# Tile 1's norm from its transposed copy, and the per-layer gate one block behind its block

### What does this kernel compute?

```python
h = rmsnorm(x, norm_g)
z = h @ w_in                      # 1024 -> xa | ga | xb | gb | ma | mb
ya = rg_lru(conv4(xa)) * silu(ga)
yb = multiscale_pool(xb) * silu(gb)
m = sigmoid(ma) * (ya @ w_proj_lru) + sigmoid(mb) * (yb @ w_proj_pool)
x = x + m @ w_out
gate = sigmoid(rmsnorm(x, ple_norm_g) @ w_ple_gate)
x = x + gate * (p @ w_ple_proj)
y = rmsnorm(x, final_g)
```

### What was edited?

Phase 1: tile 1's row-major loads and its row-wise scale are gone. ScalarE squares tile 1's transposed x (`x1`), VectorE adds the eight squares (`SUMS`), and a matmul with ones and Ln/Exp spread the scale as for tile 0. The eight `x1` loads are issued at steps 0 to 2, and tile 2's row loads at steps 3 to 6 instead of 4 to 7. The first projection of each tile waits for each normalised block by itself. Phase 2: the raw residual rows are copied to bfloat16 on ScalarE and transposed; `ple_norm_g` is multiplied into the gate weights, which ScalarE casts block by block from float32 stages; the row's scale becomes the scale operand of the gate's Tanh. The gate of block t-1 stands where that of block t-2 stood, and the final scaling on VectorE stands ahead of the gate's operations.

```diff
+SUMS = {2: ((0, 1, 0),), 3: ((2, 3, 0), (0, 4, 1)), 4: ((5, 6, 0), (0, 2, 3), (5, 7, 4), (0, 5, 6))}
...
-    for t in range(NU + 2):
+    for t in range(NU + 1):
         if t < NU:
             place["d0", t] = len(place)
             place["d1", t] = len(place)
-        if t >= 2:
+        if t >= 1:
             for name in ("g0", "e0", "g1", "e1"):
-                place[name, t - 2] = len(place)
+                place[name, t - 1] = len(place)
...
+                def load_pg(k):
+
+                    if k >= 2:
+                        e.wait_ge(a_wpg, k - 1)
+                    e.dma_start(out=stage[k % 2][:], in_=w_pg_d[:, k]).then_inc(d_st[k % 2], 16)
+
...
-                    if q < 6:
+                    if q < 5:
                         e.wait_ge(a_xs, q + 1)
-                    if q == 0:
-                        load_rows1(0, 1, xin[:], d_xin)
-                        load_rows1(1, 1, xalt, d_xalt)
-                    if q == 1:
-                        load_rows1(2, 2, x23, d_x23)
-                    if q in (1, 2, 3, 4):
-                        load_x1(2 * q - 2)
-                        load_x1(2 * q - 1)
-                    if 4 <= q < 8:
-                        load_rows(q - 4)
+                        for k in {0: (0, 1), 1: (2, 3, 4), 2: (5, 6, 7)}.get(q, ()):
+                            load_x1(k)
+                    if 3 <= q < 7:
+                        load_rows(q - 3)
...
+                    if q == NQ + GLAG - 1:
+                        filled1(e, "i", NQ - 1)
+                        load_pg(0)
+                        e.wait_ge(a_ss, 4 * NT - 8)
+                        load_pg(1)
                     if q == NQ + GLAG:
                         filled1(e, "ga", NQ - 1)
-                        e.wait_ge(d_scrw, 272)
+                        e.wait_ge(d_scrw, 144)
                         e.dma_start(out=w_out[:], in_=scr_wout).then_inc(d_wout, 16)
                         load_m(0)
                         load_x(0)
-                    if q == NQ + GLAG + 1:
+                    if q > NQ + GLAG and q - NQ - GLAG + 1 < 8:
+                        load_pg(q - NQ - GLAG + 1)
+                    if q == NQ + GLAG + 2:
+                        e.dma_start(out=w_pe[:], in_=scr_wpe).then_inc(d_wout, 16)
                         load_x(1)
-                        e.dma_start(out=w_pg[:], in_=scr_wpg).then_inc(d_wpg, 16)
-                    if q == NQ + GLAG + 2:
...
-                def rstd(src, dst, a_sem, a_n, p_sem, i, n):
+                def rstd(src, dst, a_sem, a_n, p_sem, i, n, w=1.0):
                     e.wait_ge(a_sem, a_n)
-                    e.tensor_scalar(out=dst, in0=src, scalar1=1.0 / D, scalar2=EPS, op0=ALU.mult,
+                    e.tensor_scalar(out=dst, in0=src, scalar1=w / D, scalar2=w * EPS, op0=ALU.mult,
...
                 for t in range(NU + 2):
                     if t < NU:
-                        rstd(stat2[:, 0, t:t + 1], stat2[:, 1, t:t + 1], a_s2, t + 1, p_r2, t, 1)
+                        rstd(stat2[:, 0, t:t + 1], stat2[:, 1, t:t + 1], a_s2, t + 1, p_r2, t, 1, 4.0)
                     if t >= 2:
                         rstd(stat2[:, 2, t - 2:t - 1], stat2[:, 3, t - 2:t - 1], a_s3, t - 1, p_r3, t - 2, 1)
                         if t + 1 < NU:
@@ -584,10 +577,12 @@
 
...
                             e.wait_ge(d_xa[s], 16)
-                        project("xa", q, w_f[:, XA + s], hT[j % 3], 8)
+                        if s == 0:
+                            project("xa", q, w_f[:, XA], hT[j % 3], 8, 8 * j)
+                        else:
+                            project("xa", q, w_f[:, XA + s], hT[j % 3], 8)
                     if q == 5:
                         bank, full = claim1(e, "rb", 1)
-                        e.wait_ge(v_s0, 11)
-                        e.matmul(bank[:], lhsT=ones[:], rhs=thb[:], start=True, stop=True).then_inc(full, 1)
+                        e.wait_ge(v_s1, 7)
+                        e.matmul(bank[:], lhsT=ones[:], rhs=sq1[0], start=True, stop=True).then_inc(full, 1)
                     r = q - 1
                     if 0 <= r < NQ:
...
-                    if t >= 2:
-                        i = t - 2
-                        b = i % 3
-                        if i == 0:
-                            e.wait_ge(d_wpg, 32)
-                        for h in range(2):
+                    for h in range(2):
+                        if t >= 1:
+                            i = t - 1
+                            b = i % 3
                             bank, full = claim2(e, "g%d" % h, i)
                             if h == 0:
                                 e.wait_ge(a_t2, i + 1)
+                                if i == 0:
+                                    e.wait_ge(a_wpg, 8)
                             for k in range(8):
-                                ins = e.matmul(bank[:], lhsT=x1nT[b][:, k, :], rhs=w_pg[:, k, h * 512:(h + 1) * 512],
+                                ins = e.matmul(bank[:], lhsT=x1T[b][:, k, :], rhs=w_pg[:, k, h * 512:(h + 1) * 512],
                                                start=(k == 0), stop=(k == 7))
                             ins.then_inc(full, 1)
                             bank, full = claim2(e, "e%d" % h, i)
...
-                        ins.then_inc(pe_t2, 1)
+                        if t < NU and h == (0 if t == NU - 1 else 1):
+                            e.wait_ge(a_x1, 2 * t + 2)
+                            if t >= 2:
+                                e.wait_ge(a_t2, t - 1)
+                            for k in range(8):
+                                ins = e.transpose(tp[t % 2][:, k, :], x1b[t % 3][:, k * 128:(k + 1) * 128], ident[:])
+                            ins.then_inc(pe_t2, 1)
 
             @block.scalar
             def _(e):
@@ -711,24 +699,35 @@
 
                     if i == 1 or i == 3:
                         src = xalt
...
+                def spread_rms(j):
+
+                    bank = filled1(e, "rb", j)
+                    if j == 1:
+                        e.wait_ge(v_h, 8)
+                    e.activation(out=rbc[:], in_=bank[:], func=AF.Ln, scale=1.0 / D, bias=col(EP)).then_inc(a_rb, 1)
+                    e.wait_ge(a_rb, 2 * j + 1)
+                    e.activation(out=rbc[:], in_=rbc[:], func=AF.Exp, scale=-0.5).then_inc(a_rb, 1)
+
...
+                    if NQ + GLAG <= q < NQ + GLAG + 8:
+                        k = q - NQ - GLAG
+                        if k == 0:
+                            filled1(e, "ga", NQ - 1)
+                        e.wait_ge(d_st[k % 2], 16 * (k // 2 + 1))
+                        e.activation(out=w_pg[:, k, :], in_=stage[k % 2][:], func=AF.Copy, scale=col(G2 + k)).then_inc(a_wpg, 1)
+                    for k in {1: (0, 1), 2: (2, 3, 4), 3: (5, 6, 7)}.get(q, ()):
+                        e.wait_ge(d_xc[k], 32)
+                        if k == 4:
+                            e.wait_ge(v_h, 8)
+                        e.activation(out=sq1[k], in_=x1[:, k, :], func=AF.Square).then_inc(a_s1, 1)
...
-                        i = t - 2
+                for t in range(NU + 1):
+                    if t < NU:
+                        if t >= 3:
+                            e.wait_ge(pe_t2, t - 2)
+                        for h in range(2):
+                            hs = slice(h * 512, (h + 1) * 512)
+                            e.wait_ge(v_x1, 2 * t + h + 1)
+                            e.activation(out=x1b[t % 3][:, hs], in_=xr[t % 5][:, hs], func=AF.Copy).then_inc(a_x1, 1)
+                    if 1 <= t <= NU:
+                        i = t - 1
+                        e.wait_ge(p_r2, 2 * i + 2)
                         for h in range(2):
                             bank = filled2(e, "g%d" % h, i)
                             if i >= 1:
                                 e.wait_ge(v_x2, 2 * (i - 1) + h + 1)
-                            e.activation(out=th[h][:], in_=bank[:], func=AF.Tanh, scale=0.5).then_inc(a_th, 1)
+                            e.activation(out=th[h][:], in_=bank[:], func=AF.Tanh, scale=stat2[:, 1, i:i + 1]).then_inc(a_th, 1)
+                            if h == 0 and t < NU:
+                                square_x1(t)
+                            if t < NU and h == (0 if t == NU - 1 else 1):
+                                transposed(t)
+                    if t == 0:
+                        square_x1(t)
+                        transposed(t)
                     if 1 <= t <= NU:
                         i = t - 1
-                        e.wait_ge(pe_t2, i + 1)
-                        if i >= 3:
-                            u = use2["g1", i - 3]
-                            e.wait_ge(full2[u % NB2], u // NB2 + 1)
-                        e.activation(out=x1nT[i % 3][:], in_=tp[i % 2][:], func=AF.Copy).then_inc(a_t2, 1)
-                    if t < NU:
-                        e.wait_ge(v_x1, 2 * t + 2)
-                        if t >= 3:
```

(119 more changed lines are left out.)

32 lines of the change are left out of this document (3 added, 29 removed).

### What does the profiler show before the change?

The page is one execution under the profiler, slowest core; times in us unless marked ns, Lnnn a source line. Parts: engine busy times, 40 slices in busy tenths (PEclk is TensorE's granted clock), DMA queues, the critical chain, the costliest instruction groups (busy, mean ns, idle before and its releaser), DMA issues.

```text
span 1132.0 us, 19199 instructions; the slowest of 8 cores (1120.9 to 1132.0 us)
## 1 busy us (share of the span) xinstructions
PE 1038.2 (92%) x4900; PEld 471.5 (42%) x4900; DVE 883.2 (78%) x1175; ACT 704.6 (62%) x1128; POOL 377.5 (33%) x656
## 2 busy tenths in 40 slices
PE   3746889999999899999999999999989999999993
PEld 0312333444444344444444444444434444444441
DVE  4659978989888788998888898778335777777774
ACT  3957866667777676776777767675214455555553
POOL 3524644323523332352333332232002333333331
PEclk9878998999999999999999999999999999999997
DMA  8965897436335533432542321112763555555541
GB/s 161 220 136 100 104 180 156 96 74 155 91 69 121 122 74 93 128 98 57 132 139 60 90 66 57 38 43 60 237 191 107 160 157 173 177 173 160 175 125 72
DMA packets 69516, 136.71 MB, mean 121 GB/s; under 512 B 7696, under 2 KB 29328, under 8 KB 69136
## 3 DMA queue, kind: packets, MB, share of 16 engines
q1 hardware_dynamic: 52096, 112.74, 33.3%
q0 software_dynamic: 15440, 21.11, 13.6%
q10 hardware_dynamic: 1872, 1.62, 0.8%
HBM read 128.23 MB, written 33.04 MB: 142 GB/s over the span
## 4 chain that ended last, share of the span: by engine, by line
PE 66%; DVE 12%; issue 8%; DMA 7%; ACT 4%; POOL 1%; DVEq 1%; SPq 0%; ACTq 0%; POOLq 0%
PE ps L591 45%; PE qs L676 8%; PE qs L689 7%; DMA xin<-x 5%; DVE bx L895 4%; DVE hT L884 3%; PE qs L696 2%; DMA wp<-scr_wp 1%; PE ps L628 1%; PE tp L705 1%; DVE th L1043 1%; PE ps L626 1%; ACT bx L778 1%; DMA x<-xT 1%; DVE bx L901 1%
## 5 line engine op out<-in xcount | busy, mean ns | idle before, releaser
L591 PE MATMUL ps<-hT,w_f_sb 128*128 128x512 bf16 x1528 | 369.6, 387 | 14.4 <-DVE hT L884 14.4
L895 DVE SCALAR_TENSOR_TENSOR bx<-xs,cst,bx 128x512 f32<-128x512 f32 x192 | 192.8, 1004 | 85.7 <-ACT bx L778 71.1
L591 PEld LDWEIGHTS ps<-hT,w_f_sb 128*128 128x128 bf16 x1528 | 151.7, 100 | 202.5 <-issue 31.1
L591 PE MATMUL ps<-hT,w_m_sb 128*128 128x512 bf16 x1024 | 232.2, 380 | 0.2 <-DVE sgb L959 0.2
L591 PEld LDWEIGHTS ps<-hT,w_m_sb 128*128 128x128 bf16 x1024 | 100.3, 98 | 122.0 <-issue 2.7
L591 PE MATMUL ps<-x,wp 128*128 128x512 bf16 x512 | 120.9, 379 | 3.3 <-DMA wp<-scr_wp 3.3
L689 PE MATMUL qs<-w_pg_sb,x1nT 128*128 128x512 bf16 x512 | 120.9, 379 | 2.6 <-ACT x1nT L853 2.6
L676 PE MATMUL qs<-w_out_sb,mI 128*128 128x512 bf16 x512 | 115.5, 379 | 0.3
L775 ACT ACTIVATE xs<-ps 128x512 f32<-128x512 f32 x64 | 37.9, 593 | 94.3 <-PE ps L591 88.4
L985 DVE TENSOR_TENSOR_SCAN be<-ba,carry,bx 128x512 f32<-128x512 f32 x64 | 84.2, 1315 | 14.4 <-DVE bx L901 14.4
L463 POOL TENSOR_SCALAR stat<-stat 128x1 f32<-128x1 f32 (+1 forms) x71 | 36.4, 513 | 173.3 <-ACT x1n L858 139.7
(11 more groups left out here) (114 smaller groups left out, 1671.6 us busy)
## 6 DMA issues: line engine op xcount, KB each, us to landing
wp<-scr_wp SPq DMA_DIRECT2D x56, 384.0 KB, 4.4
xr<-x SPq DMA_DIRECT2D x32, 512.0 KB, 3.6
y<-xr SPq DMA_DIRECT2D x32, 512.0 KB, 2.7
xT<-xT SPq DMA_DIRECT2D x48, 256.0 KB, 4.4
xin<-x SPq DMA_DIRECT2D x23, 512.0 KB, 5.9
m_scr<-mT SPq DMA_DIRECT2D x64, 128.0 KB, 2.2
mI<-m_scr SPq DMA_DIRECT2D x16, 512.0 KB, 4.5
w_f_sb<-w_in POOLq DMA_DIRECT2D x24, 256.0 KB, 19.8
```

The lines of the kernel that those rows point to most:

```text
L591: ins = e.matmul(bank[:], lhsT=w[:, k, :], rhs=src[:, k, :], start=(k == 0), stop=(k == nk - 1))
L895: e.scalar_tensor_tensor(out=y[:], in0=xs[q % 2][:, i:i + T], scalar=col(CW + i * 8 + q % 8), in1=y[:], op0=ALU.mult, op1=ALU.add).then_in ...
```

### What were the times without the change?

| what | before |
|---|---|
| median of 3 runs | 1134.02 us (1133.58 to 1134.55) |
| the profiled execution: its time / its span | 1133.56 us / 1132.0 us |
| TensorE, VectorE, ScalarE, GpSimd busy | 92%, 78%, 62%, 33% |
| window 40 to 60 us: TensorE busy, granted clock | 15.84 us, 0.82 |
| window 60 to 80 us: TensorE busy, granted clock | 7.52 us, 0.78 |
| window 80 to 100 us: TensorE busy, granted clock | 12.29 us, 0.79 |
| window 900 to 1000 us: TensorE, VectorE, ScalarE busy | 100.00, 76.65, 53.31 us, clock 1.00 |
| phase 2, first m @ w_out matmul of two successive blocks | 1054.14 and 1062.36 us: 8.22 us a block |
| the first m @ w_out matmul / the last operation on the chain of waits | 847.88 us / 1122.93 us |

### Faster or slower?

The kernel now needs 4.7% more time.

The changed kernel took 1188.08 us (median of 4 runs, 1182.24 to 1189.89) against 1134.06 us before: 1.0467 times as long, 95% interval 1.0429 to 1.0506. It is slower by 54.0 us, and inside the predicted range.

The account below looks back on a forecast made before the run. It took phase 2 to become bound by a closed loop of waits through four engines, above TensorE's 8.22 us a block. Sum: 1134 - 13 - 6 + 80 = 1195 us, range 1160 to 1225.

Parts of the forecast that it names:

- the ring: Phase 2: one gate waits for the last through four engines, 10.8 us a block against TensorE's 8.22; 80 us over 31 blocks.
- The rival: Phase 2, stated with the experiments: too little time from m @ w_out through residual and copies to transposes; no chance given.
- the two roots: Phase 2, GpSimd: inner root of block t, then final root of t-2, at 1.27 us each, 2.54 us together.
- The copies and the Tanh: Phase 2, ScalarE: two copies and a Tanh at about 0.6 us each, 1.8 us of the round.
- the gate: Phase 2: from the gate to the final squares, 3.01 us of the round.
- The start of phase 1: Early phase 1: most of ScalarE's 12.46 us and TensorE's 16.17 us waits for tile 2's rows go; 13 us less.
- the seven additions of tile 1's squares: Phase 1: the seven new additions were claimed to be hidden, with no time given for them.
- The handover to phase 2 and the drain: Passage from phase 1 to phase 2 and a shorter drain at the end: some 6 us less.
- The case named for the other side: Phase 2: engines keep a block of slack, TensorE stays at 8.22 us a block, time 1115 us; chance of faster 0.14.
- A dip of TensorE's clock: Phase 2: idle gaps on TensorE may also lower its clock; no size given.
- the two smaller terms: The gains forecast outside the phase 2 loop: 13 us early in phase 1, some 6 us at handover and drain.

### Why was the prediction right in its main cause and off in its terms?

The main cause is a closed order of waits in phase 2, and it was forecast as that. VectorE does the final scaling of block t-2 ahead of the gate of t-1; the scaling needs a root that GpSimd computes behind the inner root of block t; that needs ScalarE's squares of t, behind a Tanh, the copies and the squares that follow the previous gate. Most of the changed kernel's blocks took 10.45 us where TensorE's matmuls take 8.22. With GpSimd's two roots exchanged and nothing else, the kernel took 1117.0 us instead of 1188.08, and 8.22 us a block: 71 us are this ring's. With the scaling put behind the gate on VectorE instead, it took 1114.63 us. With the ring left closed and one Tanh of 0.57 us taken out of it, a block took 9.86 us and the kernel 1171.02. The rival, too little time between m @ w_out and the transposes, would have left the time of all three as it was.

That each engine keeps its program's order is what closes the ring. The Trainium skill says so in "PSUM — Partial Sum Buffer", section "Engine vs sequencer instructions": the queues of ScalarE, VectorE and GpSimdE are strict first in, first out. The traces agree: in the changed kernel GpSimd's final root, whose squares were read out by 1013.86 us, stood until 1017.66 us, behind an inner root that started at 1016.68; with the two exchanged it started 0.17 us after its squares were read out (1008.69 to 1008.86).

The terms, one by one:

- The ring, predicted at 10.8 us a block and 80 us in all, measured 10.45 and 71. The step that was mis-sized is the two roots, taken at 1.27 us each from a block of the kernel before; in the ring they took 0.98 and 1.00. The copies and the Tanh were over by a little too (1.8 against 1.61), and the gate under (3.01 against 3.29).
- The start of phase 1, predicted at 13 us, is the term that failed: with the kernel before given phase 1's part of the change alone, the gain was 6.9 us, about half. The wait that was to go did go (ScalarE 12.46 us to none, TensorE's gap 16.17 to 2.66). But the prediction called the seven additions of tile 1's squares hidden and gave the new work no price. In the run with phase 1's part alone, averaged over the eight cores, TensorE's gap fell from 13.98 to 2.35 us, but the matmul one step ahead of it came 5.3 us later (68.08 instead of 62.77). There, tile 1's squares wait for their own loads on ScalarE, so that a matmul one step earlier still comes 2.2 us later (56.04 instead of 53.87), and the matmul with ones that spreads the scale, which waited 0.04 us before, waits 2.66 us for the last of the seven additions. Ln and Exp add one table load of 1.28 us on ScalarE behind it. These are readings of traces; no run took the pieces out one by one.
- The handover to phase 2 and the drain, predicted at 6 us, are larger: with the two roots exchanged the changed kernel is 12.6 us below the kernel with phase 1's part alone (1129.65 - 1117.0). Averaged over all cores and executions, a core's span falls by 8.6 us (1118.7 to 1110.1); the other 4 us come from the spread, as the slowest core stands 8.1 us above that average with phase 1's part alone and 4.1 with the roots exchanged. Of the 8.6, phase 2 itself gives 3.7 us against the kernel before (from its first matmul to the end of the span 1115.9 - 835.48 = 280.4 us, against 1132.0 - 847.88 = 284.1). The rest comes ahead of it. The wait for merge weights there (3.27 us on the slowest core before, between none and 3.1 on the cores with phase 1's part alone) is gone on every core, which also bears on the spread; how much is its due was not separated.
- The case named for the other side, a ring that does not bind, was put at 1115 us. That is where the kernel lands once the order is opened (1117.0 and 1114.63). Here the engines left no slack, and it was not reached.
- A dip of TensorE's clock was feared. It is there (mean granted clock 0.97 in the window from 900 to 1000 us, 1.00 before). In the block looked at, TensorE stood for 2.20 us ahead of its transposes, and then the granted clock was 0.67 on average (1026.19 to 1031.33 us), so part of that stretch ran at the lower of its two levels, 1.2 instead of 2.4 GHz. This cost nothing: the block's m @ w_out took 5.30 us instead of 3.62, and the scaling passes still came 10.45 us apart (1018.66, 1029.11 and 1039.56).

So the total fell out close, 1188 against 1195. That is luck in part: the two smaller terms missed in opposite directions, by about 6 us each, and the ring was over by 9.

### What carries over to other kernels?

When work is moved nearer to its producer, write down each engine's order for one round and follow the waits until they return to the start: the sum of that ring is a floor for the round, however idle the engines are. If the ring is longer than the busiest engine's work, look for one order on a lightly loaded engine that can be turned round; here two lines on GpSimd, 29% busy, were worth 71 us. And give new work on an off-path engine a price before calling it hidden: about half of the gain forecast for phase 1 went there.

### What did the runs show of the hardware?

The root that was mis-sized shows how much GpSimd's small operations depend on VectorE. A root is two operations on 128x1 elements, a scaling and a power. The root of the kernel before that the prediction took at 1.27 us held a power of 0.83 us. The power is long where it starts while VectorE is in a pass over two SBUF operands, and so is the scaling:

```profile
1056.45 0.69 DVE L1046 SCALAR_TENSOR_TENSOR xr<-th,xr 128x512 f32<-128x512 f32 x1
1056.74 0.83 POOL L466 TENSOR_TENSOR stat<-stat,cst 128x1 f32<-128x1 f32 x1
...
1065.97 1.28 DVE L1052 SCALAR_TENSOR_TENSOR x1n<-xr,stat,g2b 128x1024 bf16<-128x1024 f32 x1 [0.88 <-POOL stat L466]
...
1066.55 0.75 POOL L463 TENSOR_SCALAR stat<-stat 128x1 f32<-128x1 f32 x1 [0.70 <-ACT junk L865]
```

VectorE's second pass here runs from 1065.97 to 1067.25, GpSimd's scaling from 1066.55 to 1067.30. From 875 to 1075 us of the kernel before, the 44 scalings that started inside such a pass took 0.20 to 1.02 us and ended 0.04 to 0.06 us behind it; the other six took 0.18. Four powers started inside one and took 0.82 to 0.83 us; the other 45 took 0.55 or 0.56. In the changed kernel's ring VectorE is idle while GpSimd works, and there the scaling took 0.18 or 0.19 us (at 1016.68 and 1017.66 us) and the power 0.55 or 0.56. With the roots exchanged a scaling took 0.58 us again, from 1004.70 to 1005.28, beside a VectorE pass over two SBUF operands from 1004.54 to 1005.23. The Trainium skill has this rule in "SBUF — State Buffer", section "Summary: rules for kernel authors": where VectorE reads two SBUF inputs while GpSimd reads SBUF, the second to issue waits until the first has finished. These rows agree with it where VectorE comes first. Where GpSimd came first they do not show it: with the scaling pass put behind the gate, a VectorE pass over two SBUF operands began at 1006.01 us, inside a power that ran from 1005.72 to 1006.27, and took 0.69 us as elsewhere. So a duration taken from a full block overstated a link of a ring in which the neighbour stands still.
